# A state space mixer computed over chunks of four tokens instead of token by token

## What was changed

The recurrence is taken in chunks of four tokens (`QC`). The scan now runs over 128 chunks, so four tiles fit side by side in 512 columns, with a decay that is zero at each tile's first column (`seg[128]`). What the chunks need around the scan is done by matmuls of 128 columns: the input of a chunk is a sum over its four tokens with weights b times a power of a (`E`), the outputs within a chunk are sums over lags of 0 to 3 tokens with matrices formed from `B_t` and `O`, and the state at the end of the chunk before enters with c times a power of a (`O`). These tables of powers are made by VectorE in the stage that also holds the projection to u (`ssm_input`), in the place of separate stages for the two. ScalarE spreads the compact tables into block form for one group of four tiles at a time (`widen`), the skip term is added to the matrix of lag 0, and GpSimd makes the decay row. The loop over the eight groups is unrolled, and the GELU moves into the scan's stage. Three slots of the weight ring hold tables and work space during these stages, so the two halves of the z weights are queued behind them. The host lays the parameters out anew without arithmetic on them.

Lines removed from `ssm_scan` stand above in the kernel before and are left out here, as are the small parameter operations kept in substance and the host's layouts.

```diff
--- before.py
+++ after.py
@@ -33,6 +33,8 @@
...
+SSM_HELD = 3
+QC = 4
...
         elif layer % 3 == 1:
-            k.want_halves("ssm_in", i["ssm_w_in"][0])
+            k.want_halves("ssm_in", i["ssm_w_in"][0][:, 0:D])
+            for n in range(SSM_HELD):
+                k.want("ssm_held", None, DC, 512)
+            k.want_halves("ssm_z", i["ssm_w_in"][0][:, D:2 * D])
             k.want_halves("ssm_glu", i["ssm_w_glu"][0])
             w_out = i["ssm_w_out"][0]
         else:
@@ -517,255 +522,354 @@
                     act.sem_inc(k.weights_used, 1)
-def ssm_scan(k):
...
+def ssm_input(k):
+    first, held = k.first["ssm_in"], k.first["ssm_held"]
+    slots = [k.slot(held + n) for n in range(SSM_HELD)]
     with ExitStack() as own:
         sb = lambda name, shape: own.enter_context(k.nc.sbuf_tensor(name, shape, F32))
...
+        small = sb("ssm_small", [P, 16, G2])
+        names = "lr li dt re im turn abs rho s0 s1 a_re a_im den k_re k_im t".split()
+        q = {name: small[:, i, :] for i, name in enumerate(names)}
+        rows = {name: k.A[:, i, :] for i, name in enumerate("lr li dt re im turn abs rho".split())}
+        rows.update({name: k.tmp[:, i, :] for i, name in enumerate("s0 s1 a_re a_im".split())})
+        E, O, _ = ssm_tables(k)
+        wide = lambda ap: ap.unsqueeze(2).to_broadcast([P, G2, 16])
...
+        with k.stage(7) as (block, product_ready, evacuated, landed, exps_done, sines_done, ready, dve_step):
             @block.sync
             def _(sp):
...
                 k.feed(sp, 0)
+                sp.dma_start(small[:, 0:3, :], k.ins["ssm_raw"].rearrange("p (a g) -> p a g", a=3)).then_inc(landed, 16)
+                sp.dma_start(k.A[:, 0:3, :], k.ins["ssm_raw_rows"].rearrange("p (a g) -> p a g", a=3)).then_inc(landed, 16)
+                for part in range(2):
+                    sp.dma_start(E[:, 0, part, :], k.ins["ssm_b_rows"][part]).then_inc(landed, 16)
+                    sp.dma_start(O[part][:, 0, :], k.ins["ssm_c"][part]).then_inc(landed, 16)
+                    sp.dma_start(slots[part][:, (QC + 1) * T:(QC + 3) * T], k.ins["ssm_b_t"][part]).then_inc(landed, 16)
+                for n in range(SSM_HELD):
+                    sp.sem_inc(k.weights_loaded[(held + n) % SLOTS], 16)
+                assert k.issued == held
+                k.issued = held + SSM_HELD
+                k.feed(sp, 2)
+            @block.tensor
+            def _(pe):
+                for m in range(DC):
+                    if m % 4 == 0:
+                        k.loaded(pe, first + m // 4)
+                    if m >= 4:
+                        pe.wait_ge(evacuated, m - 3)
+                    accumulate(k, pe, k.ps[:, m % 4, :], first + m // 4, m % 4 * P, k.X, DC).then_inc(product_ready, 1)
             @block.scalar
             def _(act):
+                def take(m):
+                    act.wait_ge(product_ready, m + 1)
+                    act.activation(k.B[:, m, :], k.ps[:, m % 4, :], ACT.Copy).then_inc(evacuated, 1)
+                    if m % 4 == 3:
+                        act.sem_inc(k.weights_used, 1)
                 act.preload_act_table_set(LOG_EXP)
...
+                act.wait_ge(landed, 16 * 8)
+                for x in (q, rows):
+                    act.activation(x["dt"], x["dt"], ACT.Exp).then_inc(exps_done, 1)
+                take(0)
                 act.wait_ge(ready, 1)
...
+                act.activation(q["rho"], q["re"], ACT.Exp).then_inc(exps_done, 1)
+                act.wait_ge(ready, 2)
+                act.activation(rows["rho"], rows["re"], ACT.Exp).then_inc(exps_done, 1)
                 act.preload_act_table_set(SILU)
...
+                take(1)
+                for n, x in enumerate((q, rows)):
+                    act.wait_ge(ready, 3 + n)
+                    act.activation(x["s0"], x["turn"], ACT.Sin, scale=TURN).then_inc(sines_done, 1)
+                    act.activation(x["s1"], x["abs"], ACT.Sin, scale=-TURN, bias=col(k, "half_pi", 0)).then_inc(sines_done, 1)
+                for m in range(2, DC):
+                    take(m)
             @block.vector
             def _(dve):
                 step = Steps(dve, dve_step)
...
+                mult, add, sub = ALU.mult, ALU.add, ALU.subtract
+                tt = lambda out, x, y, op, wait=True: step(dve.tensor_tensor(out, x, y, op), wait=wait)
+                for n, x in enumerate((q, rows)):
+                    dve.wait_ge(exps_done, n + 1)
+                    tt(x["re"], x["lr"], x["dt"], mult, wait=False)
+                    tt(x["im"], x["li"], x["dt"], mult)
+                    dve.sem_inc(ready, 1)
+                for n, x in enumerate((q, rows)):
+                    reduce_angle(dve, step, x["im"], x["turn"], x["abs"])
+                    step(dve.scalar_tensor_tensor(x["abs"], x["turn"], -1.0, x["turn"], mult, ALU.max))
+                    dve.sem_inc(ready, 1)
+                dve.wait_ge(exps_done, 4)
+                for n, x in enumerate((q, rows)):
+                    dve.wait_ge(sines_done, 2 * n + 2)
+                    tt(x["a_im"], x["rho"], x["s0"], mult, wait=False)
+                    tt(x["a_re"], x["rho"], x["s1"], mult)
+                step(dve.tensor_scalar(q["re"], q["a_re"], -1.0, None, add))
...
+                kept = ssm_kept(k)
+                step(dve.tensor_scalar(kept["turn"], q["turn"], float(QC), None, mult), wait=False)
+                tt(kept["rho"], q["rho"], q["rho"], mult)
+                tt(kept["rho"], kept["rho"], kept["rho"], mult, wait=False)
...
+                def turn_on(re, im, by_re, by_im, re_out, im_out, sign):
+                    tt(p0, re, by_re, mult, wait=False)
+                    tt(p1, im, by_im, mult, wait=False)
+                    tt(p2, re, by_im, mult, wait=False)
+                    tt(p3, im, by_re, mult)
+                    tt(re_out, p0, p1, sub if sign > 0 else add, wait=False)
+                    if sign > 0:
+                        tt(im_out, p2, p3, add)
+                    else:
+                        tt(im_out, p3, p2, sub)
+                step(dve.tensor_copy(k.tmp[:, 4, :].rearrange("p (g h) -> p g h", h=16), wide(q["k_re"])), wait=False)
+                step(dve.tensor_copy(k.tmp[:, 5, :].rearrange("p (g h) -> p g h", h=16), wide(q["k_im"])))
+                cr, ci = O[0][:, 0, :], O[1][:, 0, :]
+                kr, ki = k.tmp[:, 4, :], k.tmp[:, 5, :]
+                tt(p0, cr, kr, mult, wait=False)
+                tt(p1, ci, ki, mult, wait=False)
+                tt(p2, cr, ki, mult, wait=False)
+                tt(p3, ci, kr, mult)
+                tt(cr, p0, p1, sub, wait=False)
+                step(dve.scalar_tensor_tensor(ci, p2, -1.0, p3, mult, sub))
+                step(dve.tensor_copy(k.tmp[:, 4, :].rearrange("p (g h) -> p g h", h=16), wide(q["a_re"])), wait=False)
+                step(dve.tensor_copy(k.tmp[:, 5, :].rearrange("p (g h) -> p g h", h=16), wide(q["a_im"])))
+                for n in range(QC - 1):
+                    turn_on(E[:, n, 0, :], E[:, n, 1, :], rows["a_re"], rows["a_im"], E[:, n + 1, 0, :], E[:, n + 1, 1, :], 1)
+                for n in range(QC):
+                    turn_on(O[0][:, n, :], O[1][:, n, :], kr, ki, O[0][:, n + 1, :], O[1][:, n + 1, :], -1)
+def ssm_tables(k):
+    held = k.first["ssm_held"]
+    slots = [k.slot(held + n) for n in range(SSM_HELD)]
+    E = k.C[:, :, :].rearrange("p (n a) t -> p n a t", a=2)
+    O = [slots[part][:, 0:(QC + 1) * T].rearrange("p (n t) -> p n t", t=T) for part in range(2)]
+    B_t = [slots[part][:, (QC + 1) * T:(QC + 3) * T].rearrange("p (g h) -> p g h", h=32) for part in range(2)]
+    return E, O, B_t
+def ssm_kept(k):
+    return {"turn": k.ssm_kept[:, 0:G2], "rho": k.ssm_kept[:, G2:2 * G2], "eye": k.ssm_kept[:, 2 * G2:3 * G2]}
+def ssm_scan(k):
+    held = k.first["ssm_held"]
+    room = k.slot(held + 2).rearrange("p (a t) -> p a t", t=T)
+    E, O, B_t = ssm_tables(k)
+    kept = ssm_kept(k)
+    NB = T // QC
+    with ExitStack() as own:
+        sb = lambda name, shape: own.enter_context(k.nc.sbuf_tensor(name, shape, F32))
+        E_wide = sb("ssm_b_wide", [P, 2, 2 * QC, 2, 64])
+        O_wide = sb("ssm_c_wide", [P, 2, 2, QC + 1, 4, 32])
+        by_tile = lambda ap: ap.rearrange("p (b m) -> p b m", b=4)
+        frac, size = [k.tmp[:, n, :] for n in range(2)], [k.tmp[:, 2 + n, :] for n in range(2)]
         sine, cosine = frac, size
...
+        scr = k.tmp[:, 4, :]
+        rho = [k.tmp[:, 5, :], room[:, 7, :]]
+        prod = [room[:, n, :] for n in range(4)]
+        rot = [room[:, 4, :], room[:, 5, :]]
+        other = [room[:, 6, :], sb("ssm_scan", [P, T])[:, :]]
+        lag = sb("ssm_lag", [P, 2, QC, 32])
+        phase = lambda ap: ap.rearrange("p (m s) -> p s m", s=QC)
+        with k.stage(15) as (block, wide_ready, frac_ready, rounded, angle_ready, table_ready, rho_ready, z_ready, z_read,
+                             lag_ready, lag_copied, products_ready, y_ready, y_read, dve_step, act_step):
```

(203 more changed lines are left out.)

171 lines of the change are left out of this document (11 added, 160 removed).

## The computation

```python
def s5_mixer(x, w_in, lam_re, lam_im, log_dt, b_re, b_im, c_re, c_im, d_skip, w_glu, b_glu, w_out):
    u, z = jnp.split(x @ w_in, 2, axis=-1)
    ug = u.reshape(bsz, seqlen, SSM_GROUPS, SSM_GROUP)
    lam = lax.complex(lam_re, lam_im)
    a_bar = jnp.exp(lam * jnp.exp(log_dt)[:, None])
    b_bar = ((a_bar - 1.0) / lam)[..., None] * lax.complex(b_re, b_im)
    bu = jnp.einsum("blgh,gph->blgp", ug, b_bar)
    a_seq = jnp.broadcast_to(a_bar, bu.shape)
    states = lax.associative_scan(_ssm_combine, (a_seq, bu), axis=1)[1]   # s_t = a s_(t-1) + bu_t
    y = jnp.einsum("blgp,ghp->blgh", states, c_mat).real + d_skip * ug
    y = jax.nn.gelu(y.reshape(bsz, seqlen, D_INNER))
    y = y * jax.nn.sigmoid(y @ w_glu + b_glu)
    return (y * jax.nn.silu(z)) @ w_out
```

## Baseline

| | |
|---|---|
| time, median of three runs | 4592.13 us (4590.36 to 4592.3) |
| time of the profiled execution | 4597.03 us |
| its span | 4595.0 us |
| TensorE matmul busy | 3763.7 us (82%) |
| VectorE busy | 1553.5 us (34%) |
| ScalarE busy | 782.4 us (17%) |
| mean granted clock of TensorE | 0.884 of full speed |

### Its profile

One profiled execution on the slowest core, in us unless ns is written; L12 is line 12 of the kernel. 1 busy time (PEld: TensorE's weight loads), 2 busy tenths in 40 slices (PEclk: granted clock), 3 DMA queues, 4 the chain that ended last, 5 costly groups with the idle time before them and its releaser, 6 DMA issues. The chain is left out here.

```text
span 4595.0 us, 47584 instructions
## 1 busy us (share of the span) xinstructions
PE 3763.7 (82%) x19008; PEld 1890.6 (41%) x19008; DVE 1553.5 (34%) x2522; ACT 782.4 (17%) x1369; POOL 74.4 (2%) x60
## 2 busy tenths in 40 slices
PE   8998567897996888899975847999986684789996
PEld 3443111343445774343422434555542343455543
DVE  1111699213115651456133572111103358211111
ACT  0001233101013430100041111111113211111110
POOL 0000000000001110000000000000000000000000
PEclk9999677898998998999986857999997685899998
DMA  4222100021213102466100202799983020279997
GB/s 143 73 105 73 37 0 0 28 78 67 75 51 115 44 17 106 156 248 229 60 19 0 110 1 75 332 429 429 429 343 113 0 92 18 75 309 429 429 429 289
DMA packets 129306, 695.70 MB, mean 151 GB/s; under 512 B 12993, under 2 KB 18625, under 8 KB 98689
## 3 DMA queue, kind: packets, MB, share of 16 engines
q1 hardware_dynamic: 109456, 649.34, 35.2%
q10 hardware_dynamic: 17392, 35.84, 2.0%
q0 software_dynamic: 2304, 8.39, 0.5%
HBM read 652.13 MB, written 41.42 MB: 151 GB/s over the span
## 5 line engine op out<-in xcount | busy, mean ns | idle before, releaser
L185 PE MATMUL banks<-work_a,weight_ring 128*128 128x512 f32 x1280 | 564.4, 602 | 63.6 <-PEq L138 39.8
L185 PE MATMUL banks<-residual,weight_ring 128*128 128x512 f32 x1280 | 563.6, 602 | 45.0 <-PEq L138 45.0
L2481 PE MATMUL banks<-weight_ring,work_c 128*64 128x512 f32 x2240 | 493.6, 593 | 26.3 <-DMA weight_ring<-in_w 24.6
L185 PEld LDWEIGHTS banks<-work_a,weight_ring 128*128 128x128 f32 x1280 | 246.9, 194 | 380.5 <-issue 356.9
L185 PEld LDWEIGHTS banks<-residual,weight_ring 128*128 128x128 f32 x1280 | 246.3, 193 | 358.1 <-issue 358.1
L185 PE MATMUL banks<-work_b,weight_ring 128*128 128x512 f32 x768 | 334.3, 593 | 4.9 <-DVE work_b L407 3.0
L2481 PEld LDWEIGHTS banks<-weight_ring,work_c 128*64 128x64 f32 x2240 | 176.6, 137 | 335.3 <-issue 286.2
L2470 PE MATMUL banks<-tmp,work_b 128*128 128x128 f32 x2368 | 279.0, 279 | 34.4 <-DVEq L2563 34.4
L2470 PEld LDWEIGHTS banks<-tmp,work_b 128*128 128x128 f32 x2368 | 271.9, 195 | 63.1 <-DVEq L2563 34.7
L2571 DVE TENSOR_TENSOR tmp<-tmp,banks 128x512 f32<-128x512 f32 x35 | 37.9, 1082 | 726.3 <-PE banks L2481 726.3
L2496 PE MATMUL banks<-weight_ring,tmp 128*64 128x512 f32 x1120 | 248.1, 594 | 29.0 <-ACT tmp L2528 29.0
(11 more groups left out here) (516 smaller groups left out, 4046.1 us busy)
## 6 DMA issues: line engine op xcount, KB each, us to landing
weight_ring<-in_w SPq DMA_DIRECT2D x210, 2048.0 KB, 17.6
weight_ring<-in_conv_w_in SPq DMA_DIRECT2D x16, 2048.0 KB, 13.3
work_b<-in_w_ada_chunks SPq DMA_DIRECT2D x12, 2048.0 KB, 8.1
work_c<-in_w_ada_chunks SPq DMA_DIRECT2D x12, 2048.0 KB, 7.9
expert_rows<-work_c ACTq DMA_DIRECT2D x35, 512.0 KB, 10.2
weight_ring<-in_ple_gate SPq DMA_DIRECT2D x8, 2048.0 KB, 9.9
weight_ring<-in_rwkv_w_rkvz SPq DMA_DIRECT2D x8, 2048.0 KB, 8.2
rwkv_scratch<-tmp ACTq DMA_DIRECT2D x48, 256.0 KB, 2.0
```

The source lines that it names most:

```text
L185: last = pe.matmul(bank, w[:, c, m:m + size], src[:, c, :], start=(c == 0), stop=(c == kc - 1))
L2481: ins = pe.matmul(k.ps[side[h], 2 + j, :], xb[:, c, side[h]], slots[j][h][:, c, :], start=(c == 0), stop=(c == DC - 1))
```

## Measured

The edit saved 4.0% of the run time.

| | before | after |
|---|---|---|
| time, median of four runs each on one chip | 4591.24 us (4589.73 to 4592.3) | 4405.88 us (4403.29 to 4410.44) |
| ratio after to before | | 0.9598, interval 0.9581 to 0.9614 |
| span of the profiled execution | 4595.0 us | 4408.6 us |
| start of the projection to u until start of the projection to z | 411.58 to 847.71 us: 436.1 us | 405.20 to 651.26 us: 246.1 us |

The kernel is 185.4 us faster, 4.0%. In the profiled executions the spans differ by 186.4 us: the mixer's stretch by 190.0 us, 6.4 us more are gained ahead of it, and 10.0 us are given back behind it.

A forecast was written before the change was run, and what follows sets the result against it. The prediction took VectorE to bound the scan, working 303.74 of 343 us. From 4592 us it took 19 us for the parameter stage and 178 us for the scan, giving 4395 us, range 4345 to 4455.

The forecast's parts named there:

- VectorE's work for four tiles: In the scan: one pass serves four tiles, about 10 us a group with the lag copies, 80 us in all.
- TensorE's work for four tiles: In the scan: 288 records of small matmuls a group, overlapping, take 10 to 21 us, likeliest 16.
- The wait in each cycle: In the scan: TensorE waits about 4 us a group for ScalarE's seven operations widening weights after an earlier output is read.
- The cycle: In the scan: 20 us a group, eight times 160, with start and tail of 12 us: 172 us against 350.
- The tables: Beside the projection: loads about 13 us, VectorE work about 55 us; scan starts near 480 instead of 499, 19 us saved.
- The strongest counter-case: In the scan: small matmuls do not overlap, 44 us a group, 354 for eight; kernel 4605 us; chance of slower 0.05.

## Afterwards

### Why the prediction was right, and where its steps were off

The change replaces a scan over 512 tokens for each of 32 tiles by a scan over 128 chunks of four tokens for four tiles at once, and pays for it with many small matmuls and with tables of powers. It took 185.4 us off, from 4591.2 to 4405.9 us (ratio 0.9598, 0.9581 to 0.9614). The forecast was 4395 us within 4345 to 4455. In what follows a cycle is the work for one group of four tiles; the scan has eight such groups. In a cycle TensorE runs four kinds of small matmul: the inputs (what four tokens add to the states), the lag matrices (the weights of the lags), the lags (what tokens add to the outputs of their own chunk) and the state terms (what the state at the end of the chunk before adds to the outputs). The clock is the share of full speed that was granted to TensorE.

**The main cause.** VectorE had 303.7 us of work in a scan stage of 343 us, waited less than 7 us there for TensorE, and so set its length. It has 78.8 us after the change, and the stage with its GELU takes 187 us. That is worth something only because the small matmuls which take over the rest run in four groups of rows or columns at the same time: with the same matmuls issued group after group the kernel took 4625.0 us, more than before the change, and the state terms of one cycle 14.7 us instead of 3.67. So the gain is a move of work from a full VectorE to a TensorE that does it in parallel. The unrolling of the hardware loop and the GELU inside the stage came with the change and were not measured apart. The second part is that the tables are made beside a projection: with the tables after it the kernel took 4452.7 us, and the stretch from projection to projection 292.3 us instead of 246.1, so this overlap is worth 46 us of the gain.

**VectorE's work for four tiles, forecast at 10 us.** It was 9.8 us a cycle. One instruction of 512 columns costs the same whether these are 512 tokens of one tile or 128 chunks of each of four tiles: a product 0.69 us and a scan 1.2 us, before and after.

**TensorE's work for four tiles, forecast at 10 to 21 us, likeliest 16.** It was 13.3 us: inputs 4.0, lag matrices 1.08, lags 4.74, state terms 3.67, which overlap a little. The estimate came from matmuls elsewhere in the kernel that alternate between groups; reading the overlap there was the step that decided the case. The Trainium skill, page "TensorEngine Tiling (Array Packing)", section Overview, gives up to four times for a dimension of at most 32. The traces agree with it for the state terms: where the clock is 1.00 in both orders, four start every 0.109 us together and one starts every 0.109 us when they are issued group after group. As a whole the inputs took 2.4 times as long group after group (9.74 against 4.0 us, both at a clock of 0.50) and the lags 3.3 times (15.64 against 4.74 us; a lower clock does not explain it, as their records start 0.23 us apart at 0.50 and at 1.00).

**The wait in each cycle, forecast at 4 us: wrong.** The forecast took it that TensorE waits for the read of the output and the widening of the next weights on ScalarE, and no more. It waited 10.4 us. VectorE's program has the rounding of the angles of group c+2 ahead of the lag copy and the input products of group c+1, and ScalarE scales those angles only after it has widened the weights of c+2. So a wait for work that nobody needed yet held up work that was due: 3.9 us of ScalarE up to the widened weights, 2.0 us more for the angles, 1.7 us of VectorE for angle and lags, 2.6 us for the products. With that one instruction moved behind the products the wait fell to 4.1 us, the cycle from 23.66 to 17.06 us and the time to 4365.2 us. So the wait of 4 us that was forecast is the wait of this other order. The forecast had the links in hand and did not follow VectorE's program order across two groups.

**The cycle, forecast at 20 us.** It was 23.66 us, from 16 + 4 against 13.3 + 10.4: the work was overestimated by 3 us and the wait underestimated by 6. From the start of the scan's stage to the projection to z went 187 us against a forecast of 172.

**The tables, forecast to end 68 us after the projection's start.** The scan's stage began 58.8 us after it. VectorE started 11.0 us in, when the data had landed (forecast 13), and took 47.5 us instead of 55, since independent instructions of 512 columns follow each other at 0.60 to 0.63 us instead of 0.69 and the copies and simple scalings take 0.43 us. TensorE's projection of 57.6 us then set the end. This step gained 10 us more than forecast, which offset over half of what the longer cycle cost.

**What was not in the sum.** The mixer is reached 6.4 us earlier. In the kernel before all engines wait at the end of layer 0 until SyncE has issued three weight loads, the last two 4.1 us, and the normalisation then runs at a lower clock (8.6 us for matmuls that take 7.1). The placeholders in the changed kernel's ring stop SyncE ahead of these loads. The kernel before with only these three loads issued a stage later reached the mixer at 405.3 us like the changed one (411.6 before); its whole time moved by 4.2 us, within an interval that includes no change. Behind the mixer the changed kernel's profiled execution is 10.0 us longer, spread over layers whose code is unchanged. Six profiled executions with that same code took 3741 to 3757 us for it (before 3747, after 3757, matmuls group after group 3748, angles moved 3752, tables late 3741, loads moved 3744), so this is put down to no part of the change, and what makes the spread stays open.

**The total was near in part by luck.** Against the forecast the scan's stage gave 17 us less and the tables 10 us more. The 6 us gained ahead of the mixer and the 10 us lost behind it were in no term. These errors partly cancel, and the total was off by only 11 us.

**The strongest counter-case** was that small matmuls do not overlap, 44 us a cycle and 4605 us. It did not come about, but issued group by group the same matmuls cost 51.3 us a cycle, so the danger was real. Its price for the work was right: 0.14 us a record was taken, and 41.2 us for 288 records were measured. The rest is the wait, 10.4 us and not 4. With the forecast's own terms this case adds up to 4589 us (354 + 12 us in place of 350, and 19 us saved ahead); the further 16 us were laid to a dearer setup, without a row for it.

### What to carry to other kernels

Before work moves to TensorE in small pieces, look in the trace for matmuls that already alternate between 32-row or 32-column groups and divide their busy time by their records; keep the group as the innermost loop, since here the order alone decided between 4406 and 4625 us. Look too at how the moving operand (the data that is streamed past the loaded weights) is read: the inputs and the lags read every fourth element and cost twice as much as the state terms, which do not (no run changes this alone). When no engine is full in a stage any more, follow one cycle through every engine's program order, also one group ahead: an instruction for a later group can stand in front of one that is due. And table work that is no longer than a projection can be free beside it, as the 47 us here were.

### What the runs showed of the hardware

- Matmuls of 128 columns cost 0.029 us a record in four column groups (128 rows x 32 columns, clock 1.0) and 0.117 us with all 128 x 128 in use (277.0 us for 2368 records of another stage). Issued one after the other in one column group they start 0.213 us apart at a clock of 0.50 and 0.109 us apart at 1.00.
- The lags (32 x 32 in four diagonal groups) and the inputs (32 x 128 in four row groups) start four at a time every 0.23 us, at a clock of 0.50 and of 1.00 alike, which at 1.00 is twice the time of the state terms. One lag at a time also takes 0.23 us at either clock. The Trainium skill, "TensorEngine Tiling (Array Packing)", section Restrictions and Gotchas, says that different row tiles cannot access one PSUM bank at the same time. The lags write from four row groups into one bank and the inputs into four banks, and both take the same 0.23 us, so no cost of sharing a bank shows here. What both have, and the state terms have not, is a moving operand with a stride of four elements. Matmuls of 32 rows whose moving operand is contiguous take 0.429 us for 512 columns at a clock of 1.00 in the kernel before, 0.107 us for 128. That points to the stride, but no run changes it alone.
- The granted clock stood at 0.50 in the inputs of each cycle, right after 10.4 us without matmuls, and at 0.96 and 1.0 in the lags and state terms that follow; with waits of 4.1 us the mean over the stage rose from 0.76 to 0.86.
- Issuing one weight load of 2 MB takes SyncE 0.37 us, but two more right behind it took 4.1 us together. At the end of the stage before the mixer every engine waited for that.
